# HGRN heads: decay gates ahead of the sigmoid gates on ScalarE and VectorE, decayed queries behind the keys

**Profiler page.** The page is one execution under the profiler, slowest core; times in us unless marked ns, Lnnn a source line. Parts: engine busy times, 40 slices in busy tenths (PEclk is TensorE's granted clock), DMA queues, the critical chain, the costliest instruction groups (busy, mean ns, idle before and its releaser), DMA issues.

```text
span 3318.5 us, 58495 instructions
## 1 busy us (share of the span) xinstructions
PE 3220.8 (97%) x19042; PEld 2561.1 (77%) x19042; DVE 1561.2 (47%) x3122; ACT 742.5 (22%) x1444; POOL 2081.8 (63%) x3460
## 2 busy tenths in 40 slices
PE   7999999999999989899999999999999999999899
PEld 6777777777878768678877777887888888888687
DVE  4455555546566654841167676132344234423500
ACT  2111111123232310410044444011121112111300
POOL 6544455547777758688744444787667666766575
PEclk9999999999999989899999999999999999999999
DMA  4111111122222213233311111333222222222132
GB/s 145 53 56 54 52 52 52 53 68 76 70 76 76 76 57 95 67 89 93 88 58 32 44 43 46 92 98 89 77 70 77 81 74 71 77 81 74 53 114 88
DMA packets 459564, 239.47 MB, mean 72 GB/s; under 512 B 27901, under 2 KB 456120, under 8 KB 458936
## 3 DMA queue, kind: packets, MB, share of 16 engines
q1 hardware_dynamic: 455656, 232.19, 24.1%
q10 hardware_dynamic: 3792, 5.58, 0.5%
HBM read 233.52 MB, written 4.19 MB: 72 GB/s over the span
## 4 chain that ended last, share of the span: by engine, by line
PE 86%; DVE 7%; ACT 3%; issue 3%; SPq 1%; DMA 0%; DVEq 0%; ACTq 0%; PEldq 0%
PE proj L339 23%; PE proj L340 21%; PE proj L341 21%; PE work L2412 2%; ACT hg_tmp L1204 1%; PE work L667 1%; PE work L675 1%; PE work L2007 1%; PE work L339 1%; PE work L651 1%; PE work L341 1%; PE work L340 1%; PE work L1385 1%; PE work L1152 1%; PE work L1371 1%
## 5 line engine op out<-in xcount | busy, mean ns | idle before, releaser
L315 POOL TENSOR_SCALAR w_hi<-raw_weights 128x256 fp32r<-128x256 f32 x1728 | 734.7, 451 | 1213.3 <-DMA raw_weights<-w_in 450.8
L319 POOL TENSOR_TENSOR w_lo<-raw_weights,w_hi 128x256 fp32r<-128x256 f32 x1728 | 1362.8, 819 | 0.0
L339 PE MATMUL proj<-x_hi,w_hi 128*128 128x512 f32 x2976 | 1229.2, 413 | 14.2 <-DVE x_lo L1643 6.7
L340 PE MATMUL proj<-x_lo,w_hi 128*128 128x512 f32 x2976 | 1182.1, 397 | 0.0
L341 PE MATMUL proj<-x_hi,w_lo 128*128 128x512 f32 x2976 | 1181.0, 397 | 0.0
L339 PEld LDWEIGHTS proj<-x_hi,w_hi 128*128 128x128 f32 x2976 | 562.9, 189 | 163.7 <-issue 27.1
L341 PEld LDWEIGHTS proj<-x_hi,w_lo 128*128 128x128 f32 x2976 | 562.3, 189 | 137.8
L340 PEld LDWEIGHTS proj<-x_lo,w_hi 128*128 128x128 f32 x2976 | 564.3, 190 | 118.2 <-issue 2.2
L339 PE MATMUL proj<-o_hi,w_hi 128*128 128x512 f32 x256 | 102.4, 400 | 3.3 <-DVE o_lo L1042 3.3
L340 PE MATMUL proj<-o_lo,w_hi 128*128 128x512 f32 x256 | 101.8, 398 | 0.0
L341 PE MATMUL proj<-o_hi,w_lo 128*128 128x512 f32 x256 | 101.6, 397 | 0.0
(11 more groups left out here) (466 smaller groups left out, 4001.6 us busy)
## 6 DMA issues: line engine op xcount, KB each, us to landing
raw_weights<-w_in SPq DMA_DIRECT2D x260, 256.0 KB, 3.2
raw_weights<-b_w_in SPq DMA_DIRECT2D x256, 256.0 KB, 3.1
raw_weights<-a_w_in SPq DMA_DIRECT2D x100, 256.0 KB, 3.2
raw_weights<-w_out SPq DMA_DIRECT2D x64, 256.0 KB, 2.9
raw_weights<-a_w_out SPq DMA_DIRECT2D x64, 256.0 KB, 2.9
raw_weights<-b_w_out SPq DMA_DIRECT2D x64, 256.0 KB, 2.9
raw_weights<-a_w_kv_up SPq DMA_DIRECT2D x32, 256.0 KB, 2.9
mix<-x SPq DMA_DIRECT2D x4, 1024.0 KB, 8.6
```

The costliest lines, as they stand in the source:

```text
L315: pool.tensor_scalar(part(hi_v, s, q), part(raw_v, s, q), 1.0, 1.0, ALU.mult, ALU.mult).then_inc(hi_done, 1)
L319: pool.tensor_tensor(part(lo_v, s, q), part(raw_v, s, q), part(hi_v, s, q).bitcast(F32), ALU.subtract).then_inc(w_split, 1)
L339: pe.matmul(out, w_h, a_h, start=start, stop=False)
L340: pe.matmul(out, w_h, a_l, start=False, stop=False)
```

**Timings so far.**

| what | before |
|---|---|
| time, median of 3 | 3315.39 us (3315.33 to 3316.32) |
| the profiled execution | 3320.25 us, span 3318.5 us |
| TensorE busy | 3220.8 us (97%) |
| VectorE, ScalarE, GpSimd busy | 47%, 22%, 63% |
| HGRN heads | about 745 to 1189 us of the span |
| 857 to 913 us: TensorE, VectorE, ScalarE, GpSimd busy; granted clock | 53.65, 34.00, 17.06, 41.96 us; 0.97 |
| 969 to 1025 us: the same | 54.23, 35.15, 18.45, 43.17 us; 1.00 |
| 876 to 880 us: granted clock | 0.60 |

**Reference program.**

```python
def _hgrn2_chunkwise(q, log_f, k, i):        # 512 tokens, in chunks
    def step(S, inp):
        q_c, lf_c, k_c, i_c = inp
        b = jnp.cumsum(lf_c, axis=1)
        diff = b[:, :, None] - b[:, None, :]
        decay = jnp.where(causal, jnp.exp(jnp.where(causal, diff, 0.0)), 0.0)
        att = jnp.einsum('btshd,bshd->btsh', q_c[:, :, None] * decay, k_c)
        o_intra = jnp.einsum('btsh,bshv->bthv', att, i_c)
        o_inter = jnp.einsum('bthd,bhdv->bthv', q_c * jnp.exp(b), S)
        b_last = b[:, -1]
        k_dec = k_c * jnp.exp(b_last[:, None] - b)
        S = S * jnp.exp(b_last)[..., None] + jnp.einsum('bshd,bshv->bhdv', k_dec, i_c)
        return S, o_intra + o_inter
...
def _hgrn2_branch(hg, lb, g_norm_w):
    q, f_raw, i_in, z = jnp.split(hg, 4, axis=-1)
    q = jax.nn.silu(q)
    log_lb = jnp.log(jnp.maximum(lb, LB_FLOOR))
    log_f = jnp.logaddexp(log_lb, jnp.log1p(-lb) + jax.nn.log_sigmoid(f_raw))
    k = (1.0 - lb) * jax.nn.sigmoid(-f_raw)
    o = _hgrn2_chunkwise(...)
    o = o * lax.rsqrt(jnp.mean(o * o, -1, keepdims=True) + RMS_EPS)
    return o.reshape(...) * g_norm_w * jax.nn.silu(z)
```

**Modification.** The order of the steps on ScalarE and VectorE within a head is changed; each operation and its operands stay the same. TensorE's program is untouched. On ScalarE the three steps of the decay gate's logarithm come first, then the o_hi copy, then three steps more of the decay, and the three sigmoid steps (e, l, s, 128x1024 each) behind those, with the key and the copy "it" after them. On VectorE the decay comes first, "clip" and o_lo stand behind "lsn", the product "qz" behind "dl", and "qh" behind "kd".

```diff
-        HG_ACT = steps("hg_act", "e l s af ef lf it k dd e2 l2 eb ekd " + ... + " o osq")
-        hg_steps = ["clip qz ls lsn mx lf b qh dl kd D64"]
+        HG_ACT = steps("hg_act", "af ef lf dd e2 l2 e l s k it eb ekd " + ... + " o osq")
+        hg_steps = ["ls lsn clip mx lf b dl qz kd qh D64"]
...
 def hgrn_mix_act(act, h):
+            act.wait_ge(tile_free, T_HGRN + 4 * h + HF + 1)
+            step("af", t[0], hyt[:, HF], ACT.Abs)
+            chain()
+            step("ef", t[0], t[0], ACT.Exp, scale=-1.0)
+            chain()
+            step("lf", t[0], t[0], ACT.Ln, bias=1.0)
             act.activation(flat(o_hi4[...]), flat(mix_v[...]), ACT.Copy).then_inc(OUT1.hi.sem, 1)
+            need(HG_DVE, "ls")
+            step("dd", t[3], t[1], ACT.Abs, bias=lb_col(2))
+            chain()
+            step("e2", t[3], t[3], ACT.Exp, scale=-1.0)
+            chain()
+            step("l2", t[3], t[3], ACT.Ln, bias=1.0)
             need(HG_DVE, "clip")
             step("e", sig[:, :], sig[:, :], ACT.Exp, scale=-1.0)
             chain()
             step("l", sig[:, :], sig[:, :], ACT.Ln, bias=1.0)
             chain()
             step("s", sig[:, :], sig[:, :], ACT.Exp, scale=-1.0)
-            act.wait_ge(tile_free, T_HGRN + 4 * h + HF + 1)
-            (af, ef, lf as above)
+            need(HG_DVE, "lsn")
+            step("k", t[2], t[2], ACT.Exp, bias=lb_col(1))
             need(HG_PE, "it")
             step("it", i_t[:, :], work[1][:, :], ACT.Copy)
-            need(HG_DVE, "lsn")
-            step("k", t[2], t[2], ACT.Exp, bias=lb_col(1))
-            (dd, e2, l2 as above)
             need(HG_DVE, "b")
             step("eb", t[6], t[4], ACT.Exp)
             need(HG_DVE, "dl")
             step("ekd", t[7], t[7], ACT.Exp)
...
 def hgrn_mix_dve(dve, h):
+            need(HG_ACT, "lf")
+            chain()
+            (ls, then lsn)
             dve.wait_ge(tile_free, T_HGRN + 4 * h + 2)
-            chain()
             (clip, then o_lo)
-            need(HG_ACT, "s")
-            (qz)
-            need(HG_ACT, "lf")
-            (ls, then lsn)
             need(HG_ACT, "dd")
+            dve.wait_ge(HG_DVE.sem, HG_DVE.done("lsn", h))
             (mx; need l2, lf; b, the scan)
-            need(HG_ACT, "eb")
-            done(dve.tensor_tensor(t[5], sig[:, 0:SEQ], t[6], ALU.mult), "qh")
+            chain()
             (dl)
+            need(HG_ACT, "s")
+            done(dve.tensor_tensor(sig[:, :], sig[:, :], hy[:, 0:2 * SEQ], ALU.mult), "qz")
             need(HG_ACT, "ekd")
             (kd)
+            chain()
+            done(dve.tensor_tensor(t[5], sig[:, 0:SEQ], t[6], ALU.mult), "qh")
```

More of the change, by code:

```diff
@@ L1061, in build @@
         HG_PE = steps("hg_pe", "it kd diag " + hl("L{0}") + " KV O0 O1 O2 O3 ss inv")
-        HG_ACT = steps("hg_act", "e l s af ef lf it k dd e2 l2 eb ekd " + hl("E{0}").replace("E64", "E64 kd") + " o osq")
-        hg_steps = ["clip qz ls lsn mx lf b qh dl kd D64"]
+        HG_ACT = steps("hg_act", "af ef lf dd e2 l2 e l s k it eb ekd " + hl("E{0}").replace("E64", "E64 kd") + " o osq")
+        hg_steps = ["ls lsn clip mx lf b dl qz kd qh D64"]
         for n, m in enumerate(H_LEVELS):
@@ L1216, in hgrn_mix_act @@
             step("s", sig[:, :], sig[:, :], ACT.Exp, scale=-1.0)
-            act.wait_ge(tile_free, T_HGRN + 4 * h + HF + 1)
-            step("af", t[0], hyt[:, HF], ACT.Abs)
-            chain()
-            step("ef", t[0], t[0], ACT.Exp, scale=-1.0)
-            chain()
-            step("lf", t[0], t[0], ACT.Ln, bias=1.0)
+            need(HG_DVE, "lsn")
+            step("k", t[2], t[2], ACT.Exp, bias=lb_col(1))
             need(HG_PE, "it")
             step("it", i_t[:, :], work[1][:, :], ACT.Copy)
-            need(HG_DVE, "lsn")
-            step("k", t[2], t[2], ACT.Exp, bias=lb_col(1))
[L1228 to L1232, removed]
             need(HG_DVE, "b")
@@ L1263, in hgrn_mix_dve @@
             lb_col = lambda n: lbs[:, bass.ds(8 * n + h, 1)]
-            dve.wait_ge(tile_free, T_HGRN + 4 * h + 2)
+            need(HG_ACT, "lf")
             chain()
[L1266 to L1269, removed]
-            need(HG_ACT, "s")
-            done(dve.tensor_tensor(sig[:, :], sig[:, :], hy[:, 0:2 * SEQ], ALU.mult), "qz")
-            need(HG_ACT, "lf")
             done(dve.scalar_tensor_tensor(t[1], hyt[:, HF], 0.0, t[0], ALU.min, ALU.subtract), "ls")
@@ L1277, in hgrn_mix_dve @@
             done(ins, "lsn")
+            dve.wait_ge(tile_free, T_HGRN + 4 * h + 2)
+            done(dve.tensor_scalar(sig[:, :], hy[:, 0:2 * SEQ], -40.0, None, ALU.max), "clip")
+            dve.wait_ge(OUT1.hi.sem, h + 2)
+            part = lambda v: flat(v[:, bass.ds(h, 1), :])
+            dve.tensor_tensor(part(o_lo4), part(mix_v), part(o_hi4).bitcast(F32), ALU.subtract).then_inc(OUT1.lo.sem, 1)
             need(HG_ACT, "dd")
+            dve.wait_ge(HG_DVE.sem, HG_DVE.done("lsn", h))
             done(dve.tensor_scalar(t[1], t[1], lb_col(1), lb_col(0), ALU.add, ALU.max), "mx")
```

**Predicted.** The prediction took TensorE to set the HGRN stage's pace, idle while waiting for kd. 15.6 us of idle time, 6.5 us of clock falls and perhaps 1 us in the last head, together 23 of 3315.4, gave 3292.5 us (3286 to 3303).

**Effect.** The kernel needs nearly the same time, 0.48% less.

| what | before | with the change |
|---|---|---|
| time, median | 3315.39 us (3314.70 to 3316.32, 5 runs) | 3299.92 us (3295.98 to 3301.02, 5 runs) |
| profiled execution | 3320.25 us | 3299.92 us |
| span of the trace | 3318.5 us | 3298.1 us |
| TensorE busy | 3220.8 us (97%) | 3218.4 us (98%) |

The ratio of the times is 0.9952, with a 95% interval from 0.9937 to 0.9966: 15.5 us faster. The two traces lie 20.4 us apart, since the profiled execution of the kernel before was itself 4.9 us above its median.

The account below looks back on a forecast made before the run.

Parts of the forecast that it names:

- The wait goes altogether: HGRN heads, TensorE's wait for kd: kd ready 4 to 5 us sooner against a 2.4 us wait, some 2 us in hand.
- Queries behind the keys cost less than the lead: HGRN heads: queries moved behind kd delay the first level by 1.1 us, less than kd's lead of some 2 us.
- The falls of the clock go with the gap: Three HGRN heads, granted clock 0.60 behind the kd wait: expected to go with the gap, 2.2 us each, 6.5 us.
- The sum: HGRN heads: 15.6 us idle, 6.5 us of clock falls and perhaps 1 us in the last head, together 23 us.
- the base of the sum: Whole kernel: the time from which the 23 us were taken, 3315.4 us, giving 3292.5 us.
- Stages behind it are paced by TensorE and keep the gain: Stages behind the HGRN stage: paced by TensorE; no gain or loss of their own was put in the sum.
- The last head gives 1 us more than the others: Last HGRN head: little left to project, vector work sets the end, so it may give 1 us more.
- The rival of 3324 us: HGRN heads: ScalarE late for keys' decay, kd no sooner, first levels 1.1 us late in 8 heads; slower: chance 0.02.

**Why the prediction was right, and where its sum was too large.**

**The main cause.** TensorE came for the decayed keys (kd) of each head before VectorE had written them, and stood idle for 15.6 us over 8 heads in the first trace of the kernel before, 12.0 us in a second one. With the change the keys are ready 4.3 us ahead of TensorE in the head looked at, the idle time there is 0, and a head takes 53.7 us in place of 54.9 to 57.9 us (the first and the last aside). The kernel went from 3315.39 to 3299.92 us, ratio 0.9952 (0.9937 to 0.9966). Two runs show that this wait is the cause. In the changed kernel, two more runs per head of the scan ahead of kd put kd 2.5 us later, less than its lead, and the time stayed at 3297.5 us. Four more brought the wait back, 3.7 us of idle time in the trace, and the time rose to 3305.1 us, where the unchanged kernel took 3313.1 us on that chip.

**The wait goes altogether: right.** The prediction had kd 4 to 5 us sooner, against a wait of 2.4 us. Counted from the token sums of the head ahead (the matmuls that sum each token's squares, once a head; 849.84 us before, 842.21 us after), kd began at 23.82 us before and at 16.67 us after, 7.15 us sooner, and was written 6.75 us sooner (25.26 and 18.51 us). That is more than forecast, and so was the lead, 4.3 us and not 2. The prediction left out two waits for ScalarE that also went (0.59 us ahead of the log sum and 0.70 us ahead of kd), and the same operations took about 2 us less in that head (the scan 1.30 us for 1.64, the two halves of lsn 0.76 us for 1.72). Against that, what moved ahead of kd took 3.3 us, not 2.6. None of it mattered for the time, since the lead was already larger than the wait.

**Queries behind the keys cost less than the lead: right.** TensorE waited nowhere for the first level in the heads of the loop. With the queries alone behind the keys, and the sigmoid gates still first, the kernel took 3301.65 us. With the gates alone in the new order it took 3300.75 us. Each half of the change is enough by itself: both shorten the same way to kd, and shortening beyond TensorE's arrival is worth nothing.

**The falls of the clock go with the gap: right in the traces, wrong as a term of the sum.** In the first trace three heads ran for 4 us at a granted clock of 0.60 to 0.61 behind the wait, and took 57.86 us for 55.70 us; with the change the clock was 1.00 from 800 to 1110 us. The Trainium skill, "TensorE: Matmul & The Clock Gate", in "What's actually happening", has the lower clock as the default that activity releases; this trace agrees so far as the falls stand behind idle time. But the second trace of the unchanged kernel has the wait in all eight heads and no head of 57.9 us, in 3310.62 us. Two of its waits were as long, 2.3 to 2.4 us, and its clock stayed at 0.97 or above up to the last head. The falls were a property of one execution; how many of them a run of median time has is not known.

The sum priced them too high besides. It took 2.16 us for each from heads of 57.86 against 55.70 us, but the slow heads also waited 0.6 us longer for kd (2.35 us in place of 1.75), and the 15.6 us of idle time hold that already. Estimated from the rows, 4 us at a clock of 0.60 cost 1.6 us, three falls 4.7 us and not 6.5. The two traces of the unchanged kernel agree: their HGRN heads differ by 8.3 us, 3.6 us of wait and these 4.7.

**The step that failed is the base of the sum.** The 23 us were added up from a profiled execution of 3320.25 us and taken from a median of 3315.39 us. Within the trace the sum came out close: its HGRN heads ended 22.7 us sooner (1.5 us of it from ahead of the stage, 1.9 us in the first head, 18.5 us in the next six, 0.8 us in the last). That is in part luck. The 1.5 us are no work of the change, the last head gave 2 us less than forecast, and the 1.8 us counted twice were for the most part made up by a cost left out: the six heads each gained 0.25 us more than their idle time and the falls. The execution lay 4.9 us above the median, with a wait 3.6 us larger than the other trace's and with the falls. This is why 15.5 us were measured and not 23: 4.9 us are the base, and 2.4 us went behind the HGRN heads in this pair of traces, 7.3 us of the 7.5 us missing. The time, 3299.9 us, still fell within the range of 3286 to 3303 us.

**Stages behind it are paced by TensorE and keep the gain: right, within what one execution differs from the next.** In this pair of traces the lead shrank from 24.2 to 20.1 us in the differential attention. TensorE's work is the same there, but its clock fell five times in place of three, and by the missing clock an estimated 3.2 of these 4.1 us are such falls. Nothing shows that the change brings them: from the last head's token sums to the end of the span it took 2139.0 us here, 2136.7 and 2136.0 us in the two traces of the unchanged kernel, and 2134.0 to 2137.5 us in those of the five other kernels tried.

**The last head gives 1 us more than the others: wrong.** It gave 0.8 us in all, and not the 2.7 us of its wait and that one more. Its wait for kd (1.67 us) went, but there TensorE has little to project and follows VectorE's levels; the longest wait for their keys grew from 1.9 to 2.7 us.

**The rival of 3324 us.** It had ScalarE reach the keys' decay late, since five steps stand ahead of it. They do stand there, but VectorE works meanwhile on the scan, its differences and the sigmoid product, and waits nowhere from the bound (L1279) to kd.

**What to carry to other kernels.**

An engine that paces the kernel waits at a fixed place in its order; measure how late the other engines are there and shorten only that way, by the cheapest piece: here one operation moved, with nothing else, took the kernel from 3315.3 to 3301.7 us, and the whole change to 3299.9 us. Once the lead is positive, further shortening gains nothing, and work shorter than the lead can be added there at no cost: here 2.5 us in every head. Take the terms of a sum and the time that they are taken from out of the same execution, above all if the timed runs and the profiled one differ by a good part of the effect (here 4.9 us of 15.5). And where a slow stretch follows a longer wait, take the wait out of its price before you add both.

**What the runs showed of the hardware.**

- VectorE and GpSimd slow each other. The same two subtractions of VectorE (the halves of lsn) took 1.72 us beside GpSimd's L319 in the kernel before, and 0.76 us in the kernel after, where GpSimd stood idle until 852.10 us:

```profile
862.76 1.72 DVE L1276 TENSOR_TENSOR hg_tmp<-hg_tmp,hy 128x256 f32<-128x256 f32 x2
```

```profile
851.34 0.76 DVE L1269 TENSOR_TENSOR hg_tmp<-hg_tmp,hy 128x256 f32<-128x256 f32 x2
```

  GpSimd's four subtractions (L319) took 2.83 us in one place and 6.49 us beside four scans, both in these rows; the first is of the kernel before, the second of the one with four scans more. The scan over 128x512 took 1.30 or 1.64 us, but GpSimd was at work beside it both times, so what it takes alone is not shown. Weights did not come late for it: no wait of TensorE for w_lo in that stage exceeds 0.2 us.

```profile
852.35 2.83 POOL L319 TENSOR_TENSOR w_lo<-raw_weights,w_hi 128x256 fp32r<-128x256 f32 x4
```

```profile
856.86 6.49 POOL L319 TENSOR_TENSOR w_lo<-raw_weights,w_hi 128x256 fp32r<-128x256 f32 x4
```

  The Trainium skill, "GPSIMD Engine Reference", section "Specifications", says that GpSimd's SBUF interfaces are shared with VectorE, with contention for VectorE instructions that have two SBUF inputs. The subtractions of lsn are such instructions, and their rows agree.

- The clock can fall behind a very small gap. Ahead of the falls at 2338, 2560, 2782 and 3004 us of the kernel after, TensorE was busy for 3.75 of 4 us, with 25 or 26 matmuls, small ones among them (in the row, the stretch ahead of the first). In the first trace of the kernel before, waits of about 2.35 us were followed by a fall in three HGRN heads, and waits of about 1.8 us in later heads by none; in the second trace two waits of 2.3 to 2.4 us had no such fall behind them.

```profile
2334.00:2338.00 4.00, 3.75 (x26) 3.08 (x25) 0.15 (x1) 1.53 (x3) 0.00 (x0) 1.00 0.23 64
```

- The spread of the times differs from one series to the next by more than the kernels explain: the unchanged kernel's first five runs lay within 1.6 us, and 22 later ones within 19.8 us. Where that comes from was not tried; the comparisons above are by the runs made side by side.
